# Attention on one Trainium2 chip: TensorE issues the value products of a pair ahead of the score products of the pair three further on

## The chip, the cores and the metric

The program runs on all 8 cores of one Trainium2 chip, each core with its own share of the queries. A core has TensorE (PE in the profile, its weight loads as PEld), VectorE (DVE), ScalarE (ACT), GpSimd (POOL) and SyncE (SP), which starts most of the transfers. The metric is the device time of the slowest core, in microseconds.

## The reference

One transformer layer over 16,384 tokens of 1,024 features: a normalised input projected to queries, keys, values and gates; a sparse attention of 8 heads in 2 groups of 4 (a compressed branch, a branch over 16 selected blocks of 64 keys, and a window of 512); a second attention of 8 heads with a window of 128 and sinks; gates, an output projection, and an MLP. Of the attention this matters here:

```python
sc = einsum('bqgrd,bngd->bgrqn', qc, kc) * scale        # compressed keys
pc = masked_softmax(sc, cmp_end <= t)
_, idx = top_k(block scores made of pc, 16)             # per query and group
ss = einsum('bqgrd,bqgjkd->bgrqjk', qc, kg) * scale + bias
o_s = einsum('bgrqn,bqgnd->bqgrd', masked_softmax(ss, mask_s), vg)
sw = einsum('bqgrd,bkgd->bgrqk', qc, kwc) * scale + bias_w
o_w = einsum('bgrqk,bkgd->bqgrd', masked_softmax(sw, mask_w), vwc)
out = gs0 * oc + gs1 * o_s + gs2 * o_w
```

## The kernel before, in words

The kernel has four stages, one after another: the projections of all tokens, the rest of the queries with the compression, the attention (`stage_d`), and output projection with MLP. A core owns 16 chunks of 128 queries, j = 0 to 15. The change touches the attention alone.

The attention's work is cut into 128 **passes**. A pass is one branch (`cmp`, `win`, `swa` or `sel`) for one chunk j and one group g; the selected branch is computed over all key tiles up to the chunk, with a mask for blocks that were not selected, so its passes grow with j. A pass runs over key tiles of 128 keys, in **pairs** of two tiles (a last one may have one). There are 1,296 pairs in a fixed order, which a planner (`AttnPlan`) writes out when the program is built. Between two selected passes lie the small passes of the next chunk: `cmp`, then `win` (two pairs and a half one) and `swa` (one pair). I call such a row of small passes a **local group**.

Each pair q goes through three steps:

- `scores(q)` on TensorE (L1139, L1141): for each of the two tiles, keys times the four heads' queries, 512 columns, into `psS[q % 3]`. Tiles of `win` and `swa`, the last one of `cmp`, and the eight tiles nearest the queries in `sel` need a bias, which is a second product of 512 columns with the identity. A pair has 2 products of 512 columns, or 4 where both tiles are biased; the four biased pairs of a `sel` pass mostly stand with an unbiased pair between them (`near_between`).
- the exponential on ScalarE (L1091): one instruction over 128x1024, out of `psS[q % 3]` into one of four probability buffers (`PT`, the fourth of which the profile calls `band`, or `PC` for `cmp`).
- `values(q)` on TensorE (L1158): 8 products of 65 columns, each with its own weight load of probabilities, into `psO`, which belongs to the pass.

The waits, by semaphores: `scores(q)` waits for the exponential of pair q-3, which frees the buffer; the exponential waits for its scores, and for `values(q-4)`; `values(q)` waits for the exponential of q and, at the start of a pass, for VectorE to have emptied `psO` of two passes ago and to have finished with what was put beside the pass before. When a pass ends, VectorE copies `psO` away (L1281) and normalises it. VectorE's other work has products of TensorE behind it, which stand after `values(q)` in the order (`pair.then`): `band` (block scores, L1185 and L1188), `trb` (the transposed mask, L1195, after VectorE's choice of blocks, `pick`) and `fin` (L1201). The first `scores` of a `sel` pass waits for VectorE to have copied that transposed mask into `QA` (L1295).

The loop that the change touches is L1167 to L1170. TensorE executes in the order in which it is written; only weight loads run ahead.

Of the kernel before, what the change touches and what calls it, by code (L numbers as in the profile page):

```python
# [273 lines left out]
def build():  # L274
# [73 lines left out]
    with root:  # L348
# [572 lines left out]
        def stage_d():  # L921
# [140 lines left out]
            def pc_tile(ps):  # L1062
                return 4 * ps.g if ps.j < 8 else 0

            def beside(w):
                return psO[(w.beside.no + 1) % 2]

            def turned(w):
                return beside(w)[:].bitcast(BF16).rearrange("p (m c) -> p m c", m=8)

            def probs(q):

                pair = plan.pairs[q]
                if pair.ps.kind == "cmp":
                    t = pc_tile(pair.ps) + 2 * pair.pi
                    return PC[:, t:t + pair.width, :].rearrange("p t c -> p (t c)")
                return PT[q % 4][:, 0:512 * pair.width]
# [19 lines left out]
            def pe():  # L1097
# [46 lines left out]
                def values(q):  # L1144
                    pair = plan.pairs[q]
                    ps = pair.ps
                    p, g = ps.j % 2, ps.g
                    if pair.start and ps.no >= 2:
                        PE.wait_ge(evacuated, ps.no - 1)
                    if pair.start and ps.works_before:  # L1150
                        PE.wait_ge(m_free, ps.works_before)
                    PE.wait_ge(exp_done, q + 1)
                    pr = probs(q)
                    for h2 in range(pair.width):
                        e = ((2 * pair.pi + h2) * 2 + g) * 65
                        v = {"sel": VAf, "cmp": VCf, "win": VWj[p], "swa": V2j[p]}[ps.kind][:, e:e + 65]
                        for h in range(4):
                            mm = PE.matmul(psO[ps.no % 2][:, 65 * h:65 * h + 65], pr[:, h2 * 512 + 128 * h:h2 * 512 + 128 * h + 128], v,  # L1158
                                           start=(pair.start and h2 == 0 and h == 0), stop=(pair.stop and h2 == pair.width - 1 and h == 3))
                    mm.then_inc(o_done, 1)  # L1160
# [4 lines left out]
                scores(1)  # L1165
                scores(2)
                for q, pair in enumerate(plan.pairs):  # L1167
                    if q + 3 < len(plan.pairs):
                        scores(q + 3)
                    values(q)  # L1170
                    for w in pair.then:
                        if w.beside and w.beside.no:
                            PE.wait_ge(evacuated, w.beside.no)
                        if w.kind == "band":
                            if w.no:
                                PE.wait_ge(m_free, w.no)
                            ns = ch[w.j].nsel
                            for i in reversed(range(w.ps.n)):
                                last = i == w.ps.n - 1
                                n = ns - 32 * i if last else 32  # L1180
                                for a in range(2):
                                    h = 2 * w.half + a
                                    c0 = 256 * a + 32 * i
                                    pc = PC[:, pc_tile(w.ps) + i, h * 128:(h + 1) * 128]
                                    mm = PE.matmul(beside(w)[:, c0:c0 + n], pc, sums[:, min(i, 1), 0:n],  # L1185
                                                   start=(last and a == 0), stop=(last and i == 0 and a == 1))
                                    if not last:
                                        mm = PE.matmul(beside(w)[:, c0 + 32:c0 + 33], pc, sums[:, min(i, 1), 32:33],  # L1188
                                                       start=False, stop=(i == 0 and a == 1))
                            mm.then_inc(m_full, 1)  # L1190
                        elif w.kind == "trb":
                            PE.wait_ge(mtok_done, 2 * w.j + w.g + 1)
                            PE.wait_ge(m_free, w.no)
                            for s in range(ch[w.j].nseg):
                                mm = PE.transpose(turned(w)[:, s, :], Mtok[w.g][:, s, :], ident[:])  # L1195
                            mm.then_inc(m_full, 1)
                        elif w.kind == "fin":
                            PE.wait_ge(fcopied, 2 * w.j + w.half + 1)
                            PE.wait_ge(m_free, w.no)
                            for c4 in range(4):  # L1200
                                mm = PE.transpose(turned(w)[:, c4, :], oab[w.half][:, c4 * 128:(c4 + 1) * 128], ident[:])  # L1201
                            mm.then_inc(m_full, 1)
# [107 lines left out]
            with es:  # L1310
                pool()
                sp()
                act()
                dve()
                pe()
                end_stage()
# [531 lines left out]
```

## Time and profile before

| | |
|---|---|
| median of 3 runs | 2503.98 us (2502.28 to 2615.6) |
| the profiled execution | 2504.97 us, span of its slowest core 2503.4 us |
| cores in that execution | 2490.1 to 2503.4 us |
| TensorE busy | 2354.6 us, 94% |
| ScalarE busy | 1634.1 us, 65% |
| VectorE busy | 897.1 us, 36% |
| attention stage | about 537 to 1757 us of the span |
| products of the attention | 2,544 of L1139, 512 of L1141, 10,176 of L1158 |
| exponentials | 1,296 |

Busy times of TensorE count from the issue of a product to its modelled end, which overlaps with the next product, so that the share says little of how much room TensorE has. The distance between the starts of two neighbouring products tells more. The exponentials are read by their ends for the same reason: their records overlap.

### The profile page before, as it was taken

To read this page: it belongs to the slowest core of one execution; us is meant where nothing else is said; L and a number is where in the kernel's file an instruction comes from. 1 tells how busy PE (TensorE), PEld (TensorE's weight loads), DVE (VectorE), ACT (ScalarE), POOL (GpSimd) and SP (SyncE) were. 2 spreads that over 40 slices of the span, in tenths; PEclk is the share of its full clock that TensorE was granted. 3 is DMA by queue.
4 is the path that set the end of the run, shared out by engine and by line. 5 is a ranking of instruction groups with operands and counts; after the bars stand their busy time and mean duration, and the time that the engine had idled before them with its cause. 6 is when DMAs were issued, how large, how long until landed. Compare 5 with 4: busy or idle time off the path is not lost.

```text
span 2503.4 us, 63766 instructions; the slowest of 8 cores (2490.1 to 2503.4 us)
## 1 busy us (share of the span) xinstructions
PE 2354.6 (94%) x23856; PEld 1596.4 (64%) x23856; DVE 897.1 (36%) x2191; ACT 1634.1 (65%) x1892; POOL 138.0 (6%) x247
## 2 busy tenths in 40 slices
PE   6999999887999999999999999999899989999998
PEld 3555554434556655555555555555788778888887
DVE  4777774135644322221221212100144542222222
ACT  4455451136999999999999999999333433223332
POOL 1000002610000000000000000000000000000000
PEclk9999999989999999999999999999999989999999
DMA  8779987932333222322222222103345541111100
GB/s 227 256 252 279 267 252 184 189 58 42 62 57 53 49 44 34 50 46 31 48 45 31 44 32 37 23 10 127 88 146 160 184 144 52 35 35 35 35 18 35
DMA packets 166037, 237.56 MB, mean 95 GB/s; under 512 B 63824, under 2 KB 137680, under 8 KB 155216
## 3 DMA queue, kind: packets, MB, share of 16 engines
q1 hardware_dynamic: 134672, 173.66, 23.4%
q0 software_dynamic: 30928, 59.66, 14.0%
q8 instruction: 204, 3.34, 0.6%
q14 instruction: 89, 0.73, 0.1%
q10 hardware_dynamic: 144, 0.16, 0.0%
HBM read 222.78 MB, written 73.20 MB: 118 GB/s over the span
## 4 chain that ended last, share of the span: by engine, by line
PE 88%; issue 4%; DMA 3%; DVE 3%; ACT 1%; POOL 1%; SPq 0%; DVEq 0%; ACTq 0%; POOLq 0%
PE psS L1139 25%; PE psO L1158 12%; PE pG L1531 6%; PE pZ L1554 4%; PE pU L1554 4%; PE p_v L702 4%; PE pG L1445 4%; PE psS L1141 4%; PE pU L1531 3%; PE p_kcn L673 2%; PE p_st L653 2%; PE p_vcn L673 2%; PE p_ks L673 2%; PE pU L1457 2%; PE pZ L1470 2%
## 5 line engine op out<-in xcount | busy, mean ns | idle before, releaser
L1091 ACT ACTIVATE PT<-psS 128x1024 bf16<-128x1024 f32 x912 | 931.5, 1238 | 20.8 <-PE psS L1141 11.4
L1139 PE MATMUL psS<-QA,KT 127*128 127x512 bf16 (+1 forms) x2176 | 669.6, 379 | 52.2 <-DVE QA L1295 5.8
L1158 PEld LDWEIGHTS psO<-VAf,PT 128*128 128x128 bf16 x6528 | 306.8, 97 | 196.3 <-issue 8.6
L1091 ACT ACTIVATE band<-psS 128x1024 bf16<-128x1024 f32 (+1 forms) x304 | 379.8, 1249 | 12.3 <-PE psS L1141 7.9
L1158 PE MATMUL psO<-VAf,PT 128*128 128x65 bf16 x6528 | 331.8, 193 | 0.9 <-ACT PT L1091 0.5
L1281 DVE COPY OT<-psO 128x260 f32<-128x260 f32 x128 | 54.6, 429 | 652.0 <-PE psO L1158 649.8
L1139 PEld LDWEIGHTS psS<-QA,KT 127*128 127x128 bf16 (+1 forms) x2176 | 148.4, 97 | 125.7 <-issue 108.5
L600 DVE SCALAR_TENSOR_TENSOR uTw<-xq,gn,rs 128x512 bf16<-128x512 f32 x256 | 172.4, 747 | 103.3 <-ACT rs L565 103.3
L1720 DVE TENSOR_TENSOR GH<-yT 128x512 bf16<-128x512 bf16 x128 | 54.3, 424 | 317.2 <-ACT yT L1636 317.2
L1531 PE MATMUL pG<-u,W1m 128*128 128x256 bf16 x1376 | 158.5, 273 | 0.0
L556 ACT ACTIVATE WQ<-xq 128x2048 bf16<-128x2048 f32 x64 | 120.8, 1910 | 46.0 <-DMA xq<-xb 46.0
L1141 PE MATMUL psS<-uTw,ident 128*128 128x512 bf16 x384 | 149.3, 389 | 0.0
L1531 PEld LDWEIGHTS pG<-u,W1m 128*128 128x128 bf16 x1376 | 134.6, 98 | 15.6
L1158 PEld LDWEIGHTS psO<-VAf,band 128*128 128x128 bf16 x2176 | 102.6, 97 | 65.8 <-issue 1.8
L563 ACT ACTIVATE rs<-p_st,epst 128x512 f32<-128x512 f32 x32 | 22.0, 687 | 145.0 <-PE p_st L653 145.0
L1554 PE MATMUL pZ<-GH,KT 128*128 128x256 bf16 x1024 | 114.4, 273 | 0.0
L1554 PE MATMUL pU<-GH,KT 128*128 128x256 bf16 x1024 | 114.4, 273 | 0.0
L702 PE MATMUL p_v<-WV,uTw 128*128 128x128 bf16 (+3 forms) x1024 | 111.5, 267 | 0.0
L1158 PE MATMUL psO<-VAf,band 128*128 128x65 bf16 x2176 | 110.8, 193 | 0.5 <-ACT band L1091 0.5
L1554 PEld LDWEIGHTS pU<-GH,KT 128*128 128x128 bf16 x1024 | 100.2, 98 | 11.6
L1554 PEld LDWEIGHTS pZ<-GH,KT 128*128 128x128 bf16 x1024 | 100.2, 98 | 11.6
L1636 ACT ACTIVATE yT<-pG 128x512 bf16<-128x512 f32 x86 | 51.3, 596 | 84.6 <-PE pG L1531 81.3
(228 smaller groups left out, 3065.6 us busy)
## 6 DMA issues: line engine op xcount, KB each, us to landing
xq<-xb SPq DMA_DIRECT2D x64, 1024.0 KB, 7.1
w_d<-w_m POOLq DMA_DIRECT2D x64, 256.0 KB, 4.4
xoE<-xT_own SPq DMA_DIRECT2D x8, 1024.0 KB, 6.5
W1m<-w_d POOLq DMA_DIRECT2D x8, 1024.0 KB, 6.3
ht_d<-xoE SPq DMA_DIRECT2D x8, 1024.0 KB, 7.2
KT<-w_d POOLq DMA_DIRECT2D x2, 4096.0 KB, 15.4
QA<-qn_d SPq DMA_DIRECT2D x88, 64.0 KB, 3.7
xoE<-ht_d SPq DMA_DIRECT2D x5, 1024.0 KB, 5.8
```

The source lines that it names most:

```text
L556: ACT.activation(sq[:, 4 * h:4 * h + 4, :], xt[s][:, 4 * h:4 * h + 4, :], AF.Square).then_inc(squared, 1)
L600: DVE.scalar_tensor_tensor(uT[s][:, :, kc, :], xt[s][:, kc, :].rearrange("p (t n) -> p t n", t=4), gn[:, 0, kc:kc + 1], rs[s][:].rearrange ...
L673: mm = PE.matmul(pp[:], WK[:, kc, 128 * i:128 * i + 128], u[:, :, kc, :], start=(kc == 0), stop=(kc == 7))
L702: mm = PE.matmul(pv, u[:, t4, kc, :], WV[:, kc, 0:w], start=(kc == 0), stop=(kc == 7))
L1091: ACT.activation(probs(q), psS[q % 3][:, 0:pair.width, :].rearrange("p a c -> p (a c)"), AF.Exp).then_inc(exp_done, 1)
L1139: mm = PE.matmul(psS[q % 3][:, h2, :], lhsT, rhs, start=True, stop=not biased)
L1141: mm = PE.matmul(psS[q % 3][:, h2, :], ident[:], bias, start=False, stop=True)
L1158: mm = PE.matmul(psO[ps.no % 2][:, 65 * h:65 * h + 65], pr[:, h2 * 512 + 128 * h:h2 * 512 + 128 * h + 128], v, start=(pair.start and h2 == ...
L1281: DVE.tensor_copy(OT[ps.no % NOT][:].rearrange("p h e -> p (h e)"), psO[ps.no % 2][:, 0:260]).then_inc(evacuated, 1)
L1445: mm = PE.matmul(pG[n % 2][:, a, :], Wg[:, kc, a, fc * 128:(fc + 1) * 128], uE[eb % 2][:, :, kc, :], start=(kc == 0), stop=(kc == 7))
L1531: mm = PE.matmul(pH[n % 3][:, b, :], W1m[:, kc, hc * 128:(hc + 1) * 128], u2[:, kc, :], start=(kc == 0), stop=(kc == 7))
L1554: mm = PE.matmul(pF[m % 2][:, b, :], W2m[m // 2][:, hc, c0:c0 + 128], hid[:, hc, :], start=(hc == 0), stop=(hc == 31))
```

## The change

The two calls in TensorE's loop change places. Before, once the exponential of pair q is done, TensorE issues the score products of pair q+3 and then the value products of pair q. Now it issues the value products of q first. Nothing is added or removed, no buffer changes, and the products of `pair.then` stay behind both. ScalarE, VectorE, SyncE and GpSimd have the order that they had.

```diff
@@ -1165,9 +1165,9 @@
                 scores(1)
                 scores(2)
                 for q, pair in enumerate(plan.pairs):
+                    values(q)
                     if q + 3 < len(plan.pairs):
                         scores(q + 3)
-                    values(q)
                     for w in pair.then:
                         if w.beside and w.beside.no:
                             PE.wait_ge(evacuated, w.beside.no)
```

The first place is TensorE's order in the local group of chunk 5, group 1. `KC` are compressed keys, `KWj` the window's, `K2j` those of `swa`, `KT` all keys; `psS` are the three score buffers, `psO` the two output buffers. Before:

```order
L1158 MATMUL psO_105<-VAf,PT_71 128x65 x8
L1139 MATMUL psS_102<-QA_57,KWj_61 128x512
L1141 MATMUL psS_102<-WKw,ident 128x512
L1139 MATMUL psS_102<-QA_57,KWj_61 128x512
L1141 MATMUL psS_102<-uTw,ident 128x512
L1158 MATMUL psO_105<-VAf,PT_72 128x65 x8
L1139 MATMUL psS_103<-QA_57,KWj_61 128x512
```

With the change:

```order
L1158 MATMUL psO_105<-VAf,PT_71 128x65 x8
L1139 MATMUL psS_101<-QA_57,KC 128x512
L1141 MATMUL psS_101<-cmpm,ident 128x512
L1158 MATMUL psO_105<-VAf,PT_72 128x65 x8
L1139 MATMUL psS_102<-QA_57,KWj_61 128x512
L1141 MATMUL psS_102<-WKw,ident 128x512
L1139 MATMUL psS_102<-QA_57,KWj_61 128x512
L1141 MATMUL psS_102<-uTw,ident 128x512
L1158 MATMUL psO_104<-VCf,PC 128x65 x8
```

The window's first scores, in `psS_102`, stood ahead of the value products of `PT_72`; now they stand behind them, and those value products are the ones whose exponential frees `psS_102`.

The second place is early in the stage, TensorE's products around a `trb` (L1195), which waits for VectorE's choice of blocks, and the first scores of the `sel` pass of chunk 0, group 1. Before:

```order
L1158 MATMUL psO_105<-VWj_63,PT_71 128x65 x8
L1195 MATMUL psO_104<-ident,Mtok_86 128x128
L1139 MATMUL psS_101<-QA_55,KT 128x512
L1141 MATMUL psS_101<-uTw,ident 128x512
L1139 MATMUL psS_101<-QA_55,KT 128x512
L1141 MATMUL psS_101<-uTw,ident 128x512
L1158 MATMUL psO_105<-VWj_63,PT_72 128x65 x8
```

With the change:

```order
L1195 MATMUL psO_104<-ident,Mtok_86 128x128
L1158 MATMUL psO_105<-VWj_63,PT_72 128x65 x8
L1139 MATMUL psS_101<-QA_55,KT 128x512
L1141 MATMUL psS_101<-uTw,ident 128x512
L1139 MATMUL psS_101<-QA_55,KT 128x512
L1141 MATMUL psS_101<-uTw,ident 128x512
L1158 MATMUL psO_105<-VWj_63,PT_73 128x65 x4
```

The value products of `PT_72` now stand ahead of the scores that wait for the mask, and those of `PT_73` come directly behind these scores, ahead of the next ones.

## Rows read from the trace of the kernel before

**Rows 1.** The page: busy time by engine; ScalarE in 40 slices.

```profile
PE 2354.6 (94%) x23856; PEld 1596.4 (64%) x23856; DVE 897.1 (36%) x2191; ACT 1634.1 (65%) x1892; POOL 138.0 (6%) x247
ACT  4455451136999999999999999999333433223332
```

**Rows 2.** Windows of the attention: us, busy of PE, PEld, DVE, ACT, POOL, clock, DMA.

```profile
560.00:600.00 40.00, 30.09 (x265) 15.73 (x264) 20.29 (x76) 21.05 (x23) 0.54 (x1) 0.84 0.15 29
700.00:1757.00 1057.00, 1002.65 (x12902) 620.50 (x12899) 257.48 (x781) 1053.29 (x1160) 45.10 (x85) 1.00 0.25 45
```

**Rows 3.** Waits of ACT, 700 to 1757: us in total, times, longest.

```profile
ACT band L1091 <- PE psS L1141: 0.8, 5, 0.2
ACT PT L1091 <- PE psS L1141: 0.6, 4, 0.2
```

**Rows 4.** Waits of ACT, 537 to 700, the largest.

```profile
ACT PT L1091 <- PE psS L1141: 10.7, 12, 4.2
ACT band L1091 <- PE psS L1141: 7.1, 9, 3.8
```

**Rows 5.** Timeline, unbiased pairs: start us, us, engine, line, operation, tiles, [idle before].

```profile
725.94 0.59 PE L1139 MATMUL psS<-QA,KT 127*128 127x512 bf16 x2
726.82 0.13 PEld L1139 LDWEIGHTS psS<-QA,KT 127*128 127x128 bf16 x2 [0.17 <-issue]
726.85 0.59 PE L1139 MATMUL psS<-QA,KT 127*128 127x512 bf16 x2
727.49 1.05 ACT L1091 ACTIVATE band<-psS 128x1024 bf16<-128x1024 f32 x1
```

**Rows 6.** Timeline, PE behind ScalarE, at the end of the local group of chunk 5.

```profile
723.54 0.41 PE L1158 MATMUL psO<-VWj,PT 128*128 128x65 bf16 x8
723.78 0.60 PE L1139 MATMUL psS<-QA,KT 127*128 127x512 bf16 x2
724.22 0.41 PE L1158 MATMUL psO<-VWj,PT 128*128 128x65 bf16 x8
```

**Rows 7.** Timeline, the local group itself: ScalarE, and last products of two scores.

```profile
717.58 2.16 ACT L1091 ACTIVATE PT<-psS 128x1024 bf16<-128x1024 f32 x2
719.39 1.76 ACT L1091 ACTIVATE PC<-psS 128x1024 bf16<-128x1024 f32 x2
721.07 2.63 ACT L1091 ACTIVATE PT<-psS 128x1024 bf16<-128x1024 f32 x3
723.86 1.02 ACT L1091 ACTIVATE band<-psS 128x1024 bf16<-128x1024 f32 x1 [0.16 <-PE psS L1141]
720.54 0.38 PE L1141 MATMUL psS<-uTw,ident 128*128 128x512 bf16 x1
723.32 0.38 PE L1141 MATMUL psS<-WKw,ident 128*128 128x512 bf16 x1
```

**Rows 8.** Timeline, a biased pair of `sel`: its last product; three exponentials, its own last.

```profile
1509.05 0.38 PE L1141 MATMUL psS<-uTw,ident 128*128 128x512 bf16 x1
1507.75 3.26 ACT L1091 ACTIVATE PT<-psS 128x1024 bf16<-128x1024 f32 x3
```

**Rows 9.** Timeline, scores behind a `band` late in the stage.

```profile
1591.37 0.59 PE L1139 MATMUL psS<-QA,KT 127*128 127x512 bf16 x2
1592.11 2.85 ACT L1091 ACTIVATE PT<-psS 128x1024 bf16<-128x1024 f32 x3
```

**Rows 10.** Timeline, the early `trb` and the scores behind it.

```profile
575.16 0.58 PE L1139 MATMUL psS<-QA,KT 126*128 126x512 bf16 x1 [1.72 <-DVE QA L1295]
577.17 1.02 ACT L1091 ACTIVATE PT<-psS 128x1024 bf16<-128x1024 f32 x1 [4.20 <-PE psS L1141]
```

**Rows 11.** Timeline, PE at the lower clock, products of 512 columns and values.

```profile
560.31 0.63 PE L1141 MATMUL psS<-uTw,ident 128*128 128x512 bf16 x1
560.73 0.65 PE L1158 MATMUL psO<-VWj,PT 128*128 128x65 bf16 x8
561.19 0.62 PE L1139 MATMUL psS<-QA,KT 126*128 126x512 bf16 x1
```

## The prediction, made before the changed kernel had run

> **What bounds the kernel now.** I read the page first, for who is full and where. Over the whole span TensorE is busy 94% and ScalarE 65%, yet in the slices of the attention ScalarE stands at nine tenths or more nearly throughout [rows 1]. The window from 700 to 1757 us says the same in numbers: ScalarE 1053.3 of 1057 us, TensorE 1002.7, at the full clock of 2.4 GHz [rows 2]. Both look full, and the question is which waits. The waits of ScalarE in that window are small: its two largest entries are 0.8 and 0.6 us [rows 3]. From 537 to 700 us they are not: its two largest entries alone are 17.8 us [rows 4], and there the clock falls in part (mean 0.84 between 560 and 600) [rows 2]. So the stage has a long part that ScalarE paces and a short early part where TensorE and VectorE hold each other up.
>
> Next the timeline of ordinary pairs. Score products start at 725.94 and at 726.85, 0.91 us apart, and before the second set its weight load sat idle for 0.17 us [rows 5]: TensorE waits, once in each pair. How little it needs is seen where it runs late and does not wait: the 8 value products go from 723.54 to 723.78, **0.24 us**, two score products from 723.78 to 724.22, 0.44 us [rows 6]. That is 0.68 us for an unbiased pair, against 0.91 to 0.92 of ScalarE. A pair with two biased tiles has two products more, 0.44 us, so 1.12 us.
>
> **What the change does to a pair.** Both `scores(q+3)` and `values(q)` need the exponential of q, so the wait stays one wait, only the values take its first place. TensorE's work per pair is the same to the instruction. What moves is the moment at which scores are ready: each set now ends one group of values later, 0.24 us (0.12 where the pair has one tile). What moves the other way is `values(q)`, by 0.44 to 0.88 us earlier; its readers are VectorE (copies, done long before they are needed in the long part), the exponential of q+4, which runs three exponentials later, and GpSimd's casts, which count value products and feed only later stages. I cost these at nothing, with the three exponentials as the cover. The casts may start by as much earlier, spread over the same 1,057 us.
>
> The push of 0.24 us costs nothing as long as scores have more **room** than that before ScalarE wants them. To read room: where ScalarE waited, it started 0.16 us after the last score product ended (723.32 + 0.38 = 723.70, start 723.86) and took 1.02 us [rows 7]. Room is thus the end of an exponential, less the end of its scores, less 1.18 us.
>
> - Unbiased pair: scores end at 725.94 + 0.59 = 726.53, their exponential at 727.49 + 1.05 = 728.54 [rows 5]. Room 0.83 us. The push leaves 0.59. Cost 0. This is the ordinary pair of the long part.
> - Biased `sel` pair: scores end at 1509.05 + 0.38 = 1509.43, its exponential, the third of the row, at 1507.75 + 3.26 = 1511.01 [rows 8]. Room 0.40 us, left 0.16. Cost 0 for all 96 from chunk 4 on. If the cover went, each run of four would pay the excess about once, since ScalarE's delay gives room to the next.
> - Local group: the scores of the first window pair end at 720.54 + 0.38 = 720.92 and ScalarE starts them at 721.07 [rows 7], no room. The pair ahead of it has one tile, so its exponential is short and ScalarE comes early. From the end of the exponentials at 719.39 + 1.76 = 721.15 the next three end at 723.70, 2.55 us later, where two of 0.92 and a short one of 0.49 (721.15 less 719.74, less 0.92) would take 2.33, and the last at 724.88, 1.18 after that instead of 0.92: the group already costs about 0.48. Walked with the new order: the exponential that frees the buffer ends at 717.58 + 2.16 = 719.74 as before; value products run first for 0.24, so scores end at 721.16, ScalarE is 0.24 late; TensorE has no pause inside the group, so the lateness stays 0.24 at its last pair (there are 8 value products ahead of it once more), and after it the room returns. **0.24 us per group**, 22 groups from chunk 5 to 15: 5.3 us.
> - Scores behind a `band` of 30 small products in chunks 12 to 14: they end at 1591.37 + 0.59 = 1591.96, and their exponentials (the first of three) start at 1592.11 [rows 9], no room. 5 places like this: 1.2 us; 4 more with 0.20 to 0.22 of room: 0.1 us.
>
> **The early part**, 537 to 697 us. Eight more local groups (chunks 1 to 4, where there is a wait anyway in some) at 0.24, and up to 0.46 where the clock is at 1.2 GHz (values 560.73 to 561.19) [rows 11]: about 2.5 us. Against it stands that value products get ahead of scores that wait for VectorE. The scores behind the early `trb` wait 1.72 us for the mask in `QA` and start at 575.16, and ScalarE waits 4.20 us for them until 577.17 [rows 10]. The change does not shorten that: the mask comes from VectorE's choice of blocks, which starts from block scores that were done before. It lets values run in the wait, and puts the next value group between the first and the second score set behind it, 0.24 to 0.46 us more until the second is ready. I take 2 us for the early part as a whole. Bounds: if each of some 8 such stalls gave back one score set of 0.88 us, it would be 7 us less; if every one lost 0.46 more, 4 us more.
>
> **Sum**: 5.3 + 1.3 + 2 = 8.6 us. The profiled execution took 2504.97 us, so 2513.6; it lies 1 us over the median of 2503.98, so on the median's scale **2513 us**, 0.3% slower, which no measurement at 2% tells from none.
>
> The push itself has bounds. Its low end is 0, if ScalarE's record stretches so that the waited start hides some of it; its high end is 0.46, the slow-clock figure, the worst row of the same instructions. I take 0.24, measured at the clock of the stretch. With 0.46: 22 x 0.46 = 10, bands 9 x 0.35 = 3, biased runs 24 x 0.1 = 2, early 4: 19 us.
>
> **The rivals.**
>
> *It is hidden anyway* (2498 to 2506 us, say 2503). The local groups lose nothing more, or the early part gives back its 7 us. For it: VectorE's copies come earlier and its chain bounds the early part. Against it: the local groups show no room at all.
>
> *The push is larger than read* (2519 to 2532 us, 2524 by the 0.46). For it: a value product behind a wait cannot load its weights under a score product, as it does now. Against it: the probabilities' first load is one of 8, and the score's own weight load, now the one exposed, moves into cover in exchange.
>
> *TensorE's clock falls in the long part*, slower than before by over 2%. The pause of each pair moves from ahead of the scores to ahead of the small value products. Today the pause of 0.17 us per pair leaves the clock at 1.00 from 700 to 1757 [rows 5, 2]; it was lower in the early part, where TensorE paused for 1.72 us and the like [rows 10, 2]. At 1.2 GHz a score product takes 0.42 and the values 0.46 [rows 11], an unbiased pair 1.30 against ScalarE's 0.92: 0.38 us a pair. It decides from 130 pairs on (50 us); a quarter of the 1,160 pairs would give 2504 + 110 = 2614 us. The Trainium skill, "TensorE: Matmul & The Clock Gate", section "A second HAM failure mode: psum-queue depth-cycling", speaks for this rival: a kernel that cycled through banks each iteration paused briefly between groups of products, and its clock swung between its two levels; by that rule this kernel, three score buffers in turn with a pause each pair, should swing already. The trace disagrees so far, with 1.00 over 1057 us [rows 2]. The count and length of pauses do not change, so I give it little.
>
> *The change does not do what it says*: excluded by the order of instructions, which shows every value group moved.
>
> **How the numbers follow.** Forecast, 2507 to 2519 us: 0.70. Hidden or a small gain: 0.16. Larger push: 0.10. Clock: 0.03. A gain over 2% (under 2454 us) would need more than ScalarE's waits of the whole stage: 0.01. The predicted time is the first case's. The range leaves out the clock and the tails of the others: 2500 to 2525 us. A change of 2%, 50 us, is about what a measurement of this kernel can tell from none; so faster 0.01, same 0.96, slower 0.03.
>
> **What would show it.** Right: from 700 to 1757 the clock stays at 1.00 and the stage's last exponential ends 7 to 11 us later; ordinary pairs keep 0.92; in the local group the first window pair's exponential now waits for its scores 0.24 longer, as does that of `swa`; room of an unbiased pair is 0.59, of a biased one 0.16. Wrong: cadence of ordinary pairs over 0.92, biased pairs that make ScalarE wait, a clock under 1.00 after 700, or an early part that ends before 697 us by more than 2.

## The result, and the profile after

| | before | with the change |
|---|---|---|
| median | 2503.56 us of 7 runs | 2512.23 us of 7 runs |
| ratio, 95% interval | | 1.0038 [1.0024, 1.0051] |
| profiled execution | 2504.97 us, span 2503.4 | 2512.68 us, span 2511.1 |
| cores | 2490.1 to 2503.4 us | 2501.3 to 2511.1 us |

The change costs 0.38%, some 9 us; 2513 was forecast. Ratios, unlike medians, leave out the executions in which one die was disturbed. The page of the changed kernel answers to [rows 1] with its first two lines; the others are groups of its fifth part (line, engine, operation, tiles, count, busy us, mean ns, idle time before and what ended most of it):

```profile
PE 2359.6 (94%) x23856; PEld 1487.9 (59%) x23856; DVE 896.7 (36%) x2191; ACT 1637.6 (65%) x1892; POOL 141.1 (6%) x247
ACT  4454552136899999999999999999344432233232
...
L1139 PE MATMUL psS<-QA,KT 127*128 127x512 bf16 (+1 forms) x2176 | 671.1, 380 | 3.3 <-DVE QA L1295 3.3
L1158 PEld LDWEIGHTS psO<-VAf,PT 128*128 128x128 bf16 x6528 | 262.5, 97 | 342.2 <-issue 309.3
L1139 PEld LDWEIGHTS psS<-QA,KT 127*128 127x128 bf16 (+1 forms) x2176 | 149.7, 99 | 19.9 <-issue 4.9
```

The same three groups on the page of the kernel before:

```profile
L1139 PE MATMUL psS<-QA,KT 127*128 127x512 bf16 (+1 forms) x2176 | 669.6, 379 | 52.2 <-DVE QA L1295 5.8
L1158 PEld LDWEIGHTS psO<-VAf,PT 128*128 128x128 bf16 x6528 | 306.8, 97 | 196.3 <-issue 8.6
L1139 PEld LDWEIGHTS psS<-QA,KT 127*128 127x128 bf16 (+1 forms) x2176 | 148.4, 97 | 125.7 <-issue 108.5
```

Nothing became slower by itself: the means stand within 2 ns. The idle time moved, from ahead of the scores' weight loads (125.7 to 19.9 us) to ahead of the values' (196.3 to 342.2; the part that ends with nothing that the profile shows, "issue", grew from 8.6 to 309.3). It is TensorE's one pause in each pair. The windows of [rows 2] and the waits of ScalarE of [rows 3], 700 to 1757 us:

```profile
560.00:600.00 40.00, 30.37 (x304) 16.83 (x302) 22.53 (x86) 24.04 (x26) 1.06 (x2) 0.91 0.19 35
700.00:1757.00 1057.00, 1003.37 (x12790) 511.82 (x12787) 257.54 (x781) 1046.66 (x1152) 45.05 (x85) 1.00 0.24 44
```

```profile
ACT PT L1091 <- PE psS L1141: 3.8, 16, 0.3
ACT band L1091 <- PE psS L1141: 3.3, 14, 0.3
```

In the long part the clock is still 1.00, ScalarE is 6.6 us less busy, and its two largest waits for scores grew from 1.4 us in 9 places to 7.1 us in 30: a small loss in many places. In the short early window the clock rose from 0.84 to 0.91 on the cores shown.

To find where the time goes I compare, from here on, when exponentials end. The time from the end of the stage's first exponential to the end of a later one is taken on all 8 cores of a profiled execution; the median is set against that of the kernel before:

| us later than before | pair 70 | pair 132 | last pair | from 132 on |
|---|---|---|---|---|
| with the change | -3.7 | +0.3 | +10.0 | +9.7 |

So there are three parts: a gain of 3.7 us up to pair 70, a loss of 4.0 up to pair 132, and a slow loss of 9.7 over the long rest. In the rest, I count what each pair takes beyond the ordinary 0.917 us (0.49 for a half one): the local groups went from 7.4 to 15.8 us, the unbiased `sel` pairs lost 1.0 more (all of it at places behind a `band`: four of 0.25 us and one of 0.09), the biased ones 0.3.

**Ordinary pairs** kept their pace. Timeline (start us, us, engine, line, operation, tiles, idle before), as in [rows 5]:

```profile
727.91 0.60 PE L1139 MATMUL psS<-QA,KT 127*128 127x512 bf16 x2
728.56 0.31 PEld L1158 LDWEIGHTS psO<-VAf,PT 128*128 128x128 bf16 x8 [0.54 <-issue]
728.83 0.60 PE L1139 MATMUL psS<-QA,KT 127*128 127x512 bf16 x2
729.22 1.05 ACT L1091 ACTIVATE band<-psS 128x1024 bf16<-128x1024 f32 x1
...
1517.33 3.01 ACT L1091 ACTIVATE PT<-psS 128x1024 bf16<-128x1024 f32 x3
1518.63 0.38 PE L1141 MATMUL psS<-uTw,ident 128*128 128x512 bf16 x1
```

Scores start 0.92 us apart. The room, by the prediction's own formula: 730.27 - 728.51 - 1.18 = 0.58 us (forecast 0.59). The biased pair's scores end at 1519.01, its exponential, the third of its row, at 1520.34: room 0.15 (forecast 0.16).

**The local group** of chunk 5, as in [rows 7]:

```profile
720.36 0.40 PE L1158 MATMUL psO<-VAf,PT 128*128 128x65 bf16 x8
720.59 0.38 PE L1139 MATMUL psS<-QA,KC 126*128 126x512 bf16 x1
720.83 1.71 ACT L1091 ACTIVATE PC<-psS 128x1024 bf16<-128x1024 f32 x2
721.27 0.40 PE L1158 MATMUL psO<-VAf,PT 128*128 128x65 bf16 x8
721.61 0.38 PE L1139 MATMUL psS<-QA,KWj 126*128 126x512 bf16 x1
...
722.79 2.63 ACT L1091 ACTIVATE PT<-psS 128x1024 bf16<-128x1024 f32 x3 [0.26 <-PE psS L1141]
725.59 1.02 ACT L1091 ACTIVATE band<-psS 128x1024 bf16<-128x1024 f32 x1 [0.17 <-PE psS L1141]
```

The three exponentials now end 725.42 - 722.54 = 2.88 us behind the one ahead of them, against 2.55 before [rows 7]: 0.33 lost where 0.24 was forecast. Ten of the 22 groups are of this kind, with a one-tile pair at the end of `cmp`; they lose 0.34 to 0.52 us, nearly all in the window. In the other twelve the first window pair had room and mostly lost nothing: they lose about 0.19 in the window and 0.20 in `swa`, 0.39 together.

Why a group loses more than forecast can be read off TensorE at the place above. The eight value products at 720.36 hold the scores back by 0.23 us. The eight at 721.27 hold the window's scores back by **0.34**, though they are the same instructions at the same clock. What differs is what TensorE is told to wait for between them.

A semaphore wait is an instruction of TensorE's sequencer of its own. L1152 waits for the exponential; L1112 and L1116 are the waits of a window pass for its inputs, long arrived; L1118 is the scores' own wait for the same exponential. All records of these lines from 720.95 to 721.65 us (duration ns min/median/max, first and last start):

```profile
L1152 PEldq EVENT_SEMAPHORE  x1: 51/51/51, 721.2 to 721.2; - x1
L1112 PEldq EVENT_SEMAPHORE  x1: 51/51/51, 721.3 to 721.3; - x1
L1116 PEldq EVENT_SEMAPHORE  x1: 51/51/51, 721.4 to 721.4; - x1
L1118 PEldq EVENT_SEMAPHORE  x1: 51/51/51, 721.5 to 721.5; - x1
```

In the kernel before, around the exponential that ends at 719.74, they stand thus:

```profile
L1112 PEldq EVENT_SEMAPHORE  x1: 51/51/51, 719.1 to 719.1; - x1
L1116 PEldq EVENT_SEMAPHORE  x1: 51/51/51, 719.2 to 719.2; - x1
L1118 PEldq EVENT_SEMAPHORE  x1: 51/51/51, 719.8 to 719.8; - x1
```

Before, the input waits were passed while TensorE waited anyway, 0.5 us ahead of the exponential's end. Now they stand behind the wait for it, and are passed one after another once it is over. Unrounded, the four start 0.037, 0.162, 0.268 and 0.374 us after the exponential's end (0.125, 0.106 and 0.106 apart), and the scores 0.48 after it, where before they started 0.14 after it. The push is therefore the longer of two times that run beside each other: eight value products (0.24), and the sequencer's three more waits (0.34). The Trainium skill, "Perfetto Trace Analysis", section "Sequencer-only Instruction (DRAIN, etc)", says that the profiler shows of such an instruction only its execution, and neither its wait nor the passing on that follows. The trace agrees as far as it goes: the records are 0.051 us long and start 0.106 apart, so that over half of a wait's time lies outside its record. Which step takes it, no run here shows.

**The early part.** ScalarE's largest waits, 537 to 700 us, as in [rows 4]:

```profile
ACT PT L1091 <- PE psS L1141: 13.1, 16, 3.1
ACT band L1091 <- PE psS L1141: 8.3, 9, 3.3
```

The gain up to pair 70 comes by way of VectorE. Timeline of the kernel before, from the stage's second exponential on, with VectorE's copies out of `psO` (L1281) and into `QA` (L1295):

```profile
541.66 0.60 ACT L1091 ACTIVATE PC<-psS 128x512 bf16<-128x512 f32 x1 [2.54 <-PE psS L1141]
...
558.49 0.43 DVE L1295 COPY QA<-psO 62x512 bf16<-62x512 bf16 x1 [0.75 <-PE psO L1195]
559.27 0.39 PE L1139 MATMUL psS<-QA,KT 126*128 126x512 bf16 x1 [0.96 <-DVE QA L1295]
...
562.88 0.31 PE L1158 MATMUL psO<-VWj,PT 128*128 128x65 bf16 x4
563.29 0.43 DVE L1281 COPY OT<-psO 128x260 f32<-128x260 f32 x1 [2.96 <-PE psO L1158]
...
574.37 0.43 DVE L1295 COPY QA<-psO 62x512 bf16<-62x512 bf16 x1 [0.24 <-DVE ob L1240]
```

The same with the change:

```profile
542.99 0.60 ACT L1091 ACTIVATE PC<-psS 128x512 bf16<-128x512 f32 x1 [2.58 <-PE psS L1141]
...
558.26 0.40 PE L1158 MATMUL psO<-VWj,PT 128*128 128x65 bf16 x8
558.53 0.43 DVE L1295 COPY QA<-psO 62x512 bf16<-62x512 bf16 x1 [0.75 <-PE psO L1195]
559.31 0.38 PE L1139 MATMUL psS<-QA,KT 126*128 126x512 bf16 x1 [0.65 <-DVE QA L1295]
559.52 0.38 PE L1141 MATMUL psS<-uTw,ident 128*128 128x512 bf16 x1
...
560.18 0.28 PE L1158 MATMUL psO<-VWj,PT 128*128 128x65 bf16 x4
560.57 0.43 DVE L1281 COPY OT<-psO 128x260 f32<-128x260 f32 x1 [0.19 <-PE psO L1158]
...
572.52 0.43 DVE L1295 COPY QA<-psO 62x512 bf16<-62x512 bf16 x1 [0.24 <-DVE ob L1240]
```

The second exponential is 1.33 us later on this core, so that comes off each difference. The copy of the first mask is then 1.29 us earlier. While TensorE waits for that mask it now runs eight value products (558.26), and one score set less stands ahead of the window's last values (560.18 against 562.88). Also, the scores behind the wait run at 2.4 GHz here, 0.21 us apart, where before they fell to 1.2 GHz and 0.42 us [rows 11]. The window's copy is 4.05 us earlier, and since VectorE works in order, the next mask, 574.37 against 572.52, is 3.18 earlier. That is the mask of [rows 10]. It is so on every core: counted in the same way, the medians of the eight cores put the two masks 1.2 and 3.0 us earlier.

The loss after pair 70 stands where values open a pass. They wait for VectorE, and the next scores now stand behind them:

```profile
655.74 0.40 PE L1158 MATMUL psO<-VCf,PC 128*128 128x65 bf16 x8 [2.07 <-DVE score L1257]
655.98 0.57 PE L1139 MATMUL psS<-QA,KWj 126*128 126x512 bf16 x1
...
657.98 1.02 ACT L1091 ACTIVATE band<-psS 128x1024 bf16<-128x1024 f32 x1 [3.26 <-PE psS L1141]
```

ScalarE waits 3.26 us for scores that need nothing of VectorE; they then run at the lower clock, 0.42 us apart. Before, these scores stood ahead of the values, and ScalarE waited one pair later, for the values of the fourth pair back:

```profile
658.03 0.40 PE L1158 MATMUL psO<-VCf,PC 128*128 128x65 bf16 x8 [1.63 <-DVE score L1257]
659.02 0.60 ACT L1091 ACTIVATE PT<-psS 128x512 bf16<-128x512 f32 x1 [1.44 <-PE psO L1158]
```

The clock fell here on six of the eight cores, and they lost 3.9 to 4.1 us between pairs 70 and 132; on the other two it stayed up through all these pairs, and they lost 2.4.

### The profile page after: what moved, and what is told of

It reads as the page before. It is cut to its first block, busy times and chain, and to the rows that moved or that the text cites. A ratio compares the mean times of both kernels' runs of the same rounds, so it can differ in the third digit from the quotient of the medians.

```text
span 2511.1 us, 63766 instructions; the slowest of 8 cores (2501.3 to 2511.1 us)
## 1 busy us (share of the span) xinstructions
PE 2359.6 (94%) x23856; PEld 1487.9 (59%) x23856; DVE 896.7 (36%) x2191; ACT 1637.6 (65%) x1892; POOL 141.1 (6%) x247
## 4 chain that ended last, share of the span: by engine, by line
PE 85%; DMA 4%; issue 4%; DVE 3%; ACT 3%; POOL 1%; SPq 0%; DVEq 0%; ACTq 0%; POOLq 0%
PE psS L1139 21%; PE psO L1158 16%; PE pG L1531 6%; PE pZ L1554 4%; PE pU L1554 4%; PE psS L1141 4%; PE pG L1445 4%; PE p_v L702 4%; PE pU L1531 3%; PE p_st L653 2%; PE p_kcn L673 2%; PE p_vcn L673 2%; PE p_ks L673 2%; PE pZ L1470 2%; DMA xq<-xb 2%
## 5 line engine op out<-in xcount | busy, mean ns | idle before, releaser
L1091 ACT ACTIVATE PT<-psS 128x1024 bf16<-128x1024 f32 x912 | 908.9, 1162 | 24.6 <-PE psS L1141 16.7
L1158 PEld LDWEIGHTS psO<-VAf,PT 128*128 128x128 bf16 x6528 | 262.5, 97 | 342.2 <-issue 309.3
L1091 ACT ACTIVATE band<-psS 128x1024 bf16<-128x1024 f32 (+1 forms) x304 | 356.8, 1174 | 15.2 <-PE psS L1141 11.6
L1281 DVE COPY OT<-psO 128x260 f32<-128x260 f32 x128 | 54.4, 428 | 643.5 <-PE psO L1158 641.1
L1139 PEld LDWEIGHTS psS<-QA,KT 127*128 127x128 bf16 (+1 forms) x2176 | 149.7, 99 | 19.9 <-issue 4.9
L1158 PEld LDWEIGHTS psO<-VAf,band 128*128 128x128 bf16 x2176 | 85.7, 97 | 110.0 <-issue 105.0
```

The costliest lines, as they stand in the source:

```text
L1091: ACT.activation(probs(q), psS[q % 3][:, 0:pair.width, :].rearrange("p a c -> p (a c)"), AF.Exp).then_inc(exp_done, 1)
L1139: mm = PE.matmul(psS[q % 3][:, h2, :], lhsT, rhs, start=True, stop=not biased)
L1281: DVE.tensor_copy(OT[ps.no % NOT][:].rearrange("p h e -> p (h e)"), psO[ps.no % 2][:, 0:260]).then_inc(evacuated, 1)
```

## The experiments

All differences in time are made as above: exponentials' ends from the first on, median of 8 cores, less the same of the kernel before. Each ratio has its 95% interval, against runs of the kernel before on the same chip (medians 2503.62, 2503.67 and 2504.12 us).

### Two parts apart: the local groups, and the early part

In the first, the old order from pair 132 on where the scores to come are of a small pass, the new one elsewhere:

```diff
-                    values(q)
-                    if q + 3 < len(plan.pairs):
+                    ahead = plan.pairs[q + 3] if q + 3 < len(plan.pairs) else None
+                    first = not (q >= 132 and ahead and ahead.ps.kind != "sel")
+                    if first:
+                        values(q)
+                    if ahead:
                         scores(q + 3)
+                    if not first:
+                        values(q)
```

> The changed order, but from pair 132 on the old one wherever scores(q+3) belongs to a local group (cmp, win or swa). Theory A (only places without room pay): the local groups lose 7.4 us in all as before the change, instead of 15.8, and what is left of the 9.7 from pair 132 on is 1.3 us, at the scores behind a band and at biased pairs. Theory C (the order costs a little in every pair): most of the 9.7 stays, since 9 pairs of 10 keep the new order.

Measured: 2506.62 us, ratio 1.0008 [0.9998, 1.0018]; from pair 132 on +1.6 us (9.7 with the change). The local groups' loss is gone (7.5 us, 7.4 before). The 8.1 us between the two are most of what the change costs: only places without room pay, as expected.

In the second, the new order only in the first 132 pairs and not where a pass begins (`q < 132 and not pair.start`):

> The new order in the first 132 pairs alone, and there not where pair q starts a pass (whose values also wait for VectorE); the old order everywhere else. In the changed kernel pair 70 ends 3.7 us earlier than before and pair 132 0.3 later. Theory E: the gain is from values that run while scores wait for the mask, and it is given back where values at a pass's start wait for VectorE with the scores behind them. Then pair 70 stays near -3.5 and pair 132 and the end are at -3 to -5, time 2499 to 2501 us. Theory F: the early gain is where the clock's changes happen to fall, and comes and goes with any shift: then anything from -3 to +3 at 132.

Measured: 2501.37 us, ratio 0.9989 [0.9980, 0.9998]; -2.3 at pair 70, -2.1 at 132. The loss after pair 70 is gone, so it hangs on the starts of passes. The gain is smaller than with the change, and than the 3.5 and 3 to 5 that I expected, so the starts carry part of that too.

### What pushes the scores: products, or the sequencer's waits

First, the waits for inputs (L1112, L1116 and their like, not those that wait for VectorE) are taken out of `scores` and put ahead of the values:

```diff
                 for q, pair in enumerate(plan.pairs):
+                    if q + 3 < len(plan.pairs):
+                        inputs_ready(q + 3)
                     values(q)
```

> The changed order, but TensorE's waits for the inputs of scores(q+3) (queries, window, tables) stand ahead of values(q) again; only the waits for the exponential and the mask stay with the scores. In the changed kernel the last exponential ends 10.0 us later than before (measured from the end of the first), 9.7 of it from pair 132 on, 0.37 to 0.39 per local group, not the 0.24 forecast. Theory A: the missing 0.10 to 0.14 per group are these waits, instructions of TensorE's sequencer of about 0.1 us each, which used to be passed while TensorE waited and now stand behind the wait. Then the group costs 0.27 more than before and the part from 132 on 7 to 7.6 us. Theory B: value products simply take longer behind a wait; then 0.37 and 9.7 stay.

Then four value products ahead of the scores, and four behind:

```diff
-                    values(q)
+                    values(q, (0,))
                     if q + 3 < len(plan.pairs):
                         scores(q + 3)
+                    if pair.width == 2:
+                        values(q, (1,), False)
```

> The four value products of the first tile of a pair ahead of scores(q+3), the four of the second behind. Theory A (cost is the time that stands between the wait and the scores): the push falls from 0.34 to 0.22 (0.12 of products and 0.10 of waits), so the local groups cost 0.25 to 0.27 more than before instead of 0.38, and the part from 132 on loses 5.5 to 6.5 us. Theory D (any reordering that puts weight loads of probabilities behind the wait costs the same): 9.7 us.

Then both edits together:

> Four value products ahead of scores(q+3), four behind, and the waits for inputs ahead of both. The split alone cost as much as the whole change (9.2 us from pair 132 on), since in the first window pair of a group scores start 0.337 us later than before whether 4 or 8 products stand ahead: three waits of 0.106 us each on TensorE's sequencer outlast the products. Theory A (the push is the longer of the products and the chain of sequencer waits): with both shortened the push is 0.12 to 0.15, a group costs 0.12 to 0.17 more than before, and the part from pair 132 on loses 3 to 4 us. Theory D (what counts is that values stand first at all): 7 us as with the waits alone ahead.

And the old order of products, with the input waits of the small passes behind the wait for the exponential, from pair 132 on:

```diff
+                    if q < 132 or ps.kind == "sel":
+                        inputs_asked(q)
                     if q >= 3:
                         PE.wait_ge(exp_done, q - 2)
+                    if q >= 132 and ps.kind != "sel":
+                        inputs_asked(q)
```

> The old order of products, unchanged to the last one, but from pair 132 on the waits for inputs of the local groups' scores stand behind the wait for the exponential instead of ahead of it. Theory A: two more sequencer waits of 0.106 us now follow the wait that ends last, in the groups whose first window pair has no room (10 of 22): 0.21 us each, where the other 12 have 0.4 us of room. 2 to 3 us from pair 132 on, and no other change. Theory B (waits that are already met cost nothing): 0.

Measured. The third column is read at the place above, chunk 5, group 1: from the end of the exponential that frees the buffer to the first score product of the window.

| | median us, ratio | scores start after | loss from pair 132 on |
|---|---|---|---|
| before | | 0.14 us | |
| the change | 2512.23, 1.0038 [1.0024, 1.0051] | 0.48 | 9.7 us |
| waits ahead | 2508.83, 1.0020 [1.0010, 1.0030] | 0.38 | 7.1 |
| four products | 2515.74, 1.0047 [1.0029, 1.0066] | 0.48 | 9.2 |
| four products, waits ahead | 2508.99, 1.0025 [1.0012, 1.0037] | 0.27 | 4.0 |
| no products, waits behind | 2507.00, 1.0016 [1.0006, 1.0026] | 0.35 | 5.2 |

With the waits ahead the local groups lost 5.5 us instead of 8.3, 0.25 a group in both kinds. Halving the products alone moved nothing there (16.0 us, 15.8 with the change), where I had expected the push to shrink, and that miss pointed at the sequencer. Rows at the place, `PEld` TensorE's weight loads:

```profile
726.83 0.19 PEld L1159 LDWEIGHTS psO<-VAf,PT 128*128 128x128 bf16 x4 [0.17 <-issue]
727.17 0.10 PEld L1139 LDWEIGHTS psS<-QA,KWj 126*128 126x128 bf16 x1 [0.15 <-issue]
```

Weight loads paused for 0.15 us behind the last of the four, before the scores' own. What filled the time is the sequencer: its records of the three waits start at 0.163, 0.268 and 0.374 us after the exponential's end, as with eight products, and the scores' weight load at 0.450. With the waits ahead and all eight products, the scores start at 0.38 = 0.14 + 0.24. With four and the waits ahead it is 0.27, which is 0.14 + 4 x 0.03, but also 0.14 and the one wait that is left (0.13), so that kernel doesn't tell the two apart. With no products and two waits behind, the same kind of idle time:

```profile
718.51 0.10 PEld L1148 LDWEIGHTS psS<-QA,KWj 126*128 126x128 bf16 x1 [0.39 <-issue]
```

Here 0.35 = 0.14 + 2 x 0.105. The rule "the longer of the products and the chain of waits" gives all six values, and each holds on all eight cores within some 0.02 us. What the last kernel lost is twice what I expected: I had counted 10 groups, those whose `cmp` pass ends in a half pair, and the other 12 lost as much (0.21 to 0.38 us each), nearly all of it in their `swa` pass, which has two input waits of its own.

The two kernels with four products ahead also lose the early gain: at pair 70 they stand at +0.6 us, and at -0.3 with the waits ahead, against -3.7 and -4.7 with eight. It fits a gain that comes by VectorE, for the last four products of a full pair again stand behind the scores; but most of their cores also spent more time at half clock than in the same kernels with eight. It is why the first has the longest time of the table with no larger loss from pair 132 on.

### Work added in place of work moved

Four more products of 65 columns ahead of every score set from pair 132 on, into columns that the scores then overwrite, with the order of the change:

```diff
+                    if q >= 132:
+                        for d in range(4):
+                            PE.matmul(psS[q % 3][:, 0, 65 * d:65 * d + 65], ident[:], BS[:, 0, 0, 0:65], start=True, stop=True)
```

> The changed order with four more products of 65 columns ahead of each set of scores from pair 132 on, into the score buffer that the scores overwrite. The push by products grows from 0.24 to 0.36 us; an ordinary pair's work on TensorE from 0.68 to 0.80, still under 0.92. Theory A: the first window pair loses hardly more (its chain of waits is 0.34 already), the last pair of a group and the scores behind a band 0.12 each, and biased pairs, with 0.40 us of room, start to lose; ordinary pairs, with 0.83, nothing: 12 to 16 us from pair 132 on. Theory C (each pair pays for what stands ahead of its scores): 0.12 x 1160 = 139 us.

Measured: its profiled execution took 2544.89 us, ratio 1.020 [1.016, 1.024], from two executions 16 us apart; +42.1 us from pair 132 on, where I expected 12 to 16. Window and waits of ScalarE, 700 to 1757 us:

```profile
700.00:1757.00 1057.00, 1054.38 (x16917) 648.61 (x16916) 256.00 (x777) 1025.91 (x1116) 44.87 (x85) 1.00 0.24 42
```

The local groups rose from 15.8 to 26.4 us, the biased `sel` pairs from 0.2 to 14.6, the unbiased ones from 0.9 to 8.1, and unbiased pairs away from these places lost nothing. A biased pair needs 1.12 us of TensorE and the unbiased one beside it 0.68, together 1.80 of the 1.83 that ScalarE gives them; eight more products, 0.24, exceed it, and in a run of such pairs the excess adds up. A reordering moves scores once by 0.24 and adds nothing to that sum. So the room that I read in single pairs covers moved work, not added work.

### Where the early gain and the early loss are made

First, the new order for pairs 0 to 70 only, with the input waits ahead, and the old order from 71 on:

> The new order for pairs 0 to 70 alone, with the waits for inputs ahead in all pairs, and the old order from pair 71 on. With the waits ahead and the new order throughout, pair 70 ended 4.7 us earlier than before and pair 132 1.4 earlier. Theory E (the gain is made before pair 70 by values that run while scores wait, and given back where the values of a pass's start hold scores up): -4 to -5 at pair 70, kept to the end, time 2498.5 to 2500 us. Theory F (the gain hangs on how the early part falls against the clock): it shrinks or grows by 2 us and more after pair 70.

Measured: 2499.09 us, ratio 0.9981 [0.9970, 0.9991]; -4.1 us at pair 70 and -4.4 at the end, 0.0 from 132 on. This is the best kernel of the study: 0.19% below the kernel before, and 13 us below the change.

Then two parts of it, on the same 71 pairs and also with the input waits ahead: the new order only at the 26 pairs that end a pass (their values release a copy of VectorE), and only at the 5 pairs whose next scores open a `sel` pass and wait for its mask. And a third, the new order only where a pass begins, in pairs 71 to 131:

```diff
+                    first = q < 71 and pair.stop
+                    first = q < 71 and plan.pairs[q + 3].start and plan.pairs[q + 3].ps.kind == "sel"
+                    first = 71 <= q < 132 and pair.start
```

> With the waits for inputs ahead, the new order only at the 26 of the first 71 pairs that end a pass; the old order at all others. In the changed kernel VectorE's copy at the end of the early swa pass starts 1.25 us earlier, and with it the choice of blocks, the mask's copy and the scores that wait for it. Theory G (the early gain is VectorE's queue moved forward: its copies at a pass's end wait for the values that end the pass, and the choice of blocks stands behind these copies): most of the 4.1 us at pair 70 is there with these 26 pairs alone, -2.5 to -4. Theory E (values that run while scores wait for the mask): only a few of these pairs stand in such a wait, 0 to -1.

> With the waits for inputs ahead, the new order only at the 5 of the first 71 pairs where scores(q+3) starts a sel pass and waits for the mask; the old order at all others. Theory E as in the prediction (values run in the wait): most of the 4.1 us at pair 70 comes from these five. Theory G: they end no pass but one (none is a pass's last pair), so VectorE gets nothing earlier, 0 to -1 us at pair 70.

> With the waits for inputs ahead, the new order only at the pairs from 71 to 131 that start a pass (chunks 3 to 5); the old order at all others. In the changed kernel 4.0 us are lost from pair 70 to pair 132. Theory H: they are lost where the first values of a pass wait for VectorE, with the next scores now queued behind them: then this kernel is 0 at pair 70 and +2.5 to +4 at pair 132 and at the end. Theory F (clock, or local groups as in the later part): 0 to +1.

| | median us, ratio | pair 70 | last pair | cores, last pair |
|---|---|---|---|---|
| ends of passes | 2501.18, 0.9990 [0.9979, 1.0002] | -3.3 | -3.3 | -3.4 to -2.8 |
| ahead of the mask | 2500.61, 0.9984 [0.9973, 0.9995] | -3.1 | -3.1 | -4.3 to -1.5 |
| starts, 71 to 131 | 2506.80, 1.0012 [1.0001, 1.0023] | -1.1 | +2.2 | +0.3 to +4.4 |

The first stands where I expected it, the second does not: I expected 0 to -1, and none of its five pairs ends a pass. Nor does the third at pair 70, where I expected 0. Up to there it has the old order in every pair and only the waits for inputs ahead, as the other two and the 71-pair kernel have them, so it is what these must be compared with.

The clock comes in too. From the first exponential to pair 70, seven cores of the kernel before ran 19.3 to 20.2 us at half clock (1.2 GHz granted; the eighth core 23.8). In the kernels with the waits ahead many cores have one such stretch less, 3.4 us. Sorted by the time at half clock, the cores stand at pair 70 so many us later than the median core of the kernel before (number of cores in brackets; the few outside both columns are left out):

| | 15.5 to 16.6 us at half clock | 19.3 to 20.4 us |
|---|---|---|
| before | | -0.2 to +0.4 (7) |
| only the waits ahead | -2.2 to -1.6 (4) | -0.5 to +0.1 (2) |
| ends of passes | -3.3 (7) | -2.7 (1) |
| ahead of the mask | -3.5 to -3.3 (3) | -2.7 to -1.5 (3) |
| all 71 pairs | -4.4 to -3.9 (4) | -3.5 to -2.9 (2) |

At the same clock as before, the waits ahead alone give next to nothing, and the order gives some 3 us. So VectorE's earlier copies give most of the gain, values in the wait for the mask give 1.5 to 2.7 us alone, the two do not add up, and a stretch less at half clock goes with 0.6 to 2 us more. That both shorten the same chain through VectorE is likely, and not shown.

The third shows the loss at the starts of passes. Between pairs 70 and 132 four of its cores lost 2.5 us, with no time at half clock there, and four lost 4.0, with one such stretch. These are the two values of the change (2.4, and 3.9 to 4.1). So the wait at the starts costs 2.5 us by itself, and 1.5 more where the clock falls with it.

## Why the prediction came out, point by point

- **What bounds the kernel** held: ScalarE paces the long part, ordinary pairs kept 0.92 us, and the rooms after the change were 0.58 and 0.15 us for a forecast 0.59 and 0.16.
- **Local groups, "0.24 us per group", 22 groups, 5.3 us.** The mechanism was right: a group has less room than the push, and the lateness stays until its end. The place was right for ten groups; in the other twelve the first window pair had room, and the loss came later in the window and in `swa`, so the sign "the first window pair's exponential now waits for its scores 0.24 longer, as does that of `swa`" was met in only two groups of 22. The size was too small: 8.3 us, 0.38 a group. The failing step is "value products run first for 0.24, so scores end at 721.16". It prices the products and leaves out the instructions that [rows 7] don't show, the sequencer's waits, which came to stand behind the exponential too. Experiments with either alone put the scores 0.38 us (products) and 0.35 us (waits) behind the exponential's end, against 0.14 before; together, with the values' own wait as a fourth, 0.48. With the waits ahead again a group cost 0.25, the price that was forecast for the products.
- **Bands, 1.3 us; biased pairs, 0.** Measured 1.0 and 0.3. The scores of [rows 9] cost 0.25 us, as forecast; ScalarE now waits at them:

```profile
1601.86 0.59 PE L1139 MATMUL psS<-QA,KT 127*128 127x512 bf16 x2
...
1602.61 1.02 ACT L1091 ACTIVATE PT<-psS 128x1024 bf16<-128x1024 f32 x1 [0.20 <-PE psS L1139]
```

- **The early part, +2 us.** Measured +0.3, inside the bounds given, but as the sum of two effects that the sum did not have. "The change does not shorten that: the mask comes from VectorE's choice of blocks, which starts from block scores that were done before" was wrong. VectorE works in order, and what stands ahead of its choice of blocks was released earlier; -3.7 us, some 0.7 of them by the clock (a core with as much time at half clock as before gained 3.0). And "the wait stays one wait, only the values take its first place" does not hold at the starts of passes: there the values wait for VectorE as well, and now hold the scores behind them; +4.0 us, of which 2.4 are the wait and the rest the clock that falls in it on six cores. The sum priced the lower clock, but held the number of its stretches fixed.
- **Sum**: forecast 8.6, measured 8.3 + 1.3 + 0.3 = 9.9 us to the last exponential. The time is right within a microsecond, and that is partly luck: two terms were off by +3.0 and -1.7 us and partly cancelled, and the early term itself was the rest of -3.7 and +4.0.
- **The rivals.** Hidden: no; half of its reason, VectorE's chain in the early part, was true and gave most of the 3.7 us. Larger push: its 0.46 did not come, but a push larger than read did, from another mechanism than its weight load; the mean of a value product is unchanged, 193 ns. Clock: it stayed at 1.00 from 700 to 1757 us with three score buffers in turn and a pause in each pair. The rule of the Trainium skill, "TensorE: Matmul & The Clock Gate", section "A second HAM failure mode: psum-queue depth-cycling", has such pauses between groups swing the clock; this trace disagrees after the change as it did before.

## What to carry to other kernels

When a step is moved behind a wait, count all it issues, its semaphore waits too: ones that were free while the engine waited cost about 0.1 us each once they stand behind the wait that ends last. Ask for inputs that arrived long ago ahead of the wait for the one that comes last. An order that gains where a consumer's chain bounds the work can lose where the producer is late, so choose it by stretch: here the new order for 71 of 1,296 pairs, with the input waits ahead, gained 4 us, and for all of them without these lost 9.

## What the runs showed of the hardware

- Satisfied semaphore waits on TensorE's sequencer start 0.106 us apart (0.125 behind the one for the exponential), with records of 0.051 us, and run beside the products already issued: four in a row after an exponential's end put the next product 0.48 us behind it.
- A product behind a single wait starts 0.14 us after the exponential's end; 65-column products with a weight load each follow 0.03 us apart.
- Moved work and added work have different prices: 0.24 us moved per pair cost 10 us over 1,164 pairs, 0.12 us added per pair 32 us more.
- The same wait of some 2 us of TensorE, with scores behind it, made the next exponential 2.2 us later on the two cores where the clock stayed at 2.4 GHz, and 3.0 to 3.2 on the six where it fell to 1.2 GHz.
